# A decoder layer on eight cores: first loads on two queues and one early cast, more filler matmuls, PE waits placed earlier, and an Exp issued ahead

## The chip, the cores and the metric

The kernel runs on the 8 cores of one Trainium2 chip. Each core computes one batch element of 4096 tokens on its own; no data passes between the cores. The metric is the device time of the slowest core in microseconds (us). In the profile PE is TensorE (matmuls; PEld its weight loads), DVE is VectorE, ACT is ScalarE, POOL is GpSimd, and SP is SyncE, which only issues transfers here. ACT and POOL issue transfers too, each on a queue of its own.

## The reference, cut to what matters

```python
xn = rms_norm(h, mix_norm[l])
proj = jnp.einsum("bsd,dp->bsp", xn, w_in[l]) + b_in[l]
q, k, v, cb, cc, cx, ga, gc = jnp.split(proj, splits, axis=-1)
attn = sliding_window_attention(q, k, v, sinks[l])
conv = cb * causal_depthwise_conv(cc * cx, conv_w[l])
merged = (jax.nn.sigmoid(ga) * jnp.einsum("bsc,cd->bsd", attn, w_attn_branch[l])
          + jax.nn.sigmoid(gc) * jnp.einsum("bsc,cd->bsd", conv, w_conv_branch[l]))
h = h + jnp.einsum("bsd,de->bse", merged, w_out[l])
hn = rms_norm(h, ffn_norm[l])
up = causal_depthwise_conv(jnp.einsum("bsd,df->bsf", hn, w_up[l]), ffn_conv_w[l])
gate, val = jnp.split(up, 2, axis=-1)
h = h + jnp.einsum("bsf,fd->bsd", jax.nn.silu(gate) * val, w_down[l])
return rms_norm(h, final_norm)
```

The model width is 1024, there is one layer, and the attention window is 128 tokens.

## The kernel before

Each core works on 8 tiles (t = 0 to 7) of 512 tokens; a tile has 4 subtiles of 128 tokens. A first loop over the tiles does the mixer (attention, short convolution, gates, output projection), a second loop does the feed-forward part. All weights of one loop lie in SBUF as bf16: POOL's casting transfers bring them from float32 in HBM (`load_mixer(n)` for load n of the mixer), and tile 0 of the mixer runs while they come in. Every engine has its own program, written out in order by hand; semaphores tie them together.

**The start.** SP issues the loads of the four x subtiles of tile 0 (`load_x(0, s)`) with two small constants among them (`cbf` with the identity for transposes, `cst`). ACT issues the load of `gm`, the norm weights (4 KB). For each subtile ACT takes the sum of squares (L615), POOL makes the reciprocal root in two instructions (`root`, L999 and L1007), DVE (s = 0, 1, L873) or ACT (s = 2, 3, L630) scales the rows into `xsb`, PE transposes them (`turn_x0`, L486) and DVE copies them out of PSUM into `nT` times `gm` (`x0_turned`, L855). The first projections are done in halves of 256 tokens (`project_half`, L495), 8 halves of 8 matmuls. Ahead of this and between the transposes PE does matmuls on zeros (`warm(n)`, L474), which only keep it busy: 18, then 2 after the first transpose and 3 after the second.

**A tile of the mixer.** PE projects q in four items, k (L382), then v subtile by subtile (L528, 32 matmuls of 128 columns), then the scores of block 0 (L401), then for each of four blocks c: cx, cc, cb (L382), the product of probabilities and values (`pv`, L424) and the next block's scores. PSUM has 8 banks; `psum_order` is the list in which uses take them in turn, and `bank_free(key)` waits for whoever emptied the use 8 places earlier. `scores_ready(t, qb)` does these waits for the scores and for cx; for block 0 it stands within v, ahead of the fourth subtile, together with the wait for ACT's copy of k (`qk_done`). ACT copies q and k out of PSUM with bias (L694, L699), takes Exp of the scores (L651), copies cx (L708), and later takes the gates' Sigmoid (L724). Exp and Sigmoid live in different tables of ACT, and each change is an ACT_TABLE_LOAD that the compiler puts ahead of the first use. DVE masks the probabilities (L810), multiplies cc and cx (L901), does the convolution (L908, L913, L919) and normalises the attention rows.

**The first and the last tile** (`turned(t)`) transpose attention rows on PE (`turn_attn`, L434; ACT copies them out in `turned_rows`, L657); in the others SP does it by transfer. The x rows of tile 1 are loaded once the last but one mixer weight load has landed, are scaled by DVE (L820), and SP transposes them by transfer (L1157) into `nT` for tile 1.

Of the kernel before, what the change touches and what calls it, by code (L numbers as in the profile page):

```python
# [64 lines left out]
def psum_order(ntiles):  # L65

    order = [("nx", 0, s) for s in range(NSUB)]
    for t in range(ntiles):
        order.extend([("q", t, g) for g in range(4)])
        order.extend([("k", t), ("v", t)])  # L70

        def scores(qb):
            for pc in ([1] if (t == 0 and qb == 0) else [0, 1]):
                for kv in range(2):
                    order.append(("sc", t, qb, pc, kv))
        scores(0)
        turned = t == 0 or t == ntiles - 1
        for c in range(4):
            order.extend([("cx", t, c), ("cc", t, c)])
            if turned and c > 0:  # L80
                order.append(("at", t, c - 1))
            order.extend([("cb", t, c), ("p0", t, c), ("p1", t, c)])
            if c < 3:
                scores(c + 1)
        order.extend([("ga", t, 0), ("gc", t, 0)])
        if turned:
            order.append(("at", t, 3))
        order.extend([("ga", t, 1), ("gc", t, 1), ("ab", t, 0), ("vb", t, 0), ("ab", t, 1), ("vb", t, 1)])
        for c in range(2, 8):
            order.extend([("ga", t, c), ("gc", t, c), ("ab", t, c), ("vb", t, c)])  # L90
        for s in range(NSUB):
            order.extend([("wo", t, s, 0), ("wo", t, s, 1)])
# [21 lines left out]
def build_nc(ntiles):  # L114
# [15 lines left out]
    with ExitStack() as ctx:  # L130
# [27 lines left out]
        rcp = sb("rcp", [128, 8], F32)  # L158
        mhalf = sb("mhalf", [128, 1], F32)
# [52 lines left out]
        sk_done = newsem("sk_done")  # L212
        sq_done = newsem("sq_done")
# [155 lines left out]
        def tensor_program(pe):  # L369
# [15 lines left out]
            def scores_ready(t, qb):  # L385

                if qb == 0:
                    pe.wait_ge(qk_done, 5 * t + 5)
                    if t > 0:
                        pe.wait_ge(kvh_done, 2 * t - 1)  # L390
                for pc in ([1] if (t == 0 and qb == 0) else [0, 1]):
                    for kv in range(2):
                        bank_free(pe, ("sc", t, qb, pc, kv))
                bank_free(pe, ("cx", t, qb))
# [106 lines left out]
            warm(2)  # L501
            turn_x0(1)
            warm(3)
# [10 lines left out]
            for t in range(ntiles):  # L514
# [8 lines left out]
                bank_free(pe, key)  # L523
                for s in range(NSUB):
                    if s == 3:
                        scores_ready(t, 0)
# [18 lines left out]
                project(t, 19)  # L545
                if turned(t):
                    turn_attn(t, 3)
                project(t, 21)
# [60 lines left out]
        def scalar_program(act):  # L609
# [67 lines left out]

            act.dma_start(out=cst[:, C_GM:C_G1], in_=cst_d[:, C_GM:C_G1]).then_inc(gm_in, 16)
            act.wait_ge(set_done, 4)
# [8 lines left out]
            for t in range(ntiles):  # L688
                for g in range(4):
                    key = ("q", t, g)  # L690
                    act.wait_ge(*full(key))
                    if t > 0:
                        act.wait_ge(*full(("sc", t - 1, 3, 1, 1)))
                    act.activation(out=QT[:, g, :], in_=bank(key), func=AF.Identity, bias=cc(C_BIAS + ITEMS[g][2]),  # L694
                                   scale=1.0).then_inc(qk_done, 1)
                act.wait_ge(*full(("k", t)))
# [17 lines left out]
                for c in range(8):  # L714
                    if turned(t) and c == 1:
                        turned_rows(t, 3)
# [4 lines left out]
                    for i, kind in enumerate(("ga", "gc")):  # L721
# [3 lines left out]
                                       bias=cc(C_BIAS + ITEMS[18 + 3 * c + i][2]), scale=1.0).then_inc(sig_done, 1)  # L725
                    if 0 < t < L and 1 <= c <= 4:
                        x_square(t + 1, c - 1)
# [41 lines left out]
        def vector_program(dve):  # L769
# [99 lines left out]
            for s in range(NSUB):  # L869
# [5 lines left out]
                else:  # L875
                    x0_turned(s - 2)
            x0_turned(2)
            x0_turned(3)
# [98 lines left out]
        def gpsimd_program(pool):  # L977
# [52 lines left out]
            pool.memset(PT[0][:, 0:512], 0.0).then_inc(zero_done, 1)  # L1030
            root("x", 0, 0)
            load_mixer(0)
# [105 lines left out]
        def sync_program(sp):  # L1138
# [58 lines left out]
            load_x(0, 1)  # L1197
            sp.dma_start(out=cbf[:], in_=cbf_d).then_inc(cbf_in, 16)
            load_x(0, 2)
            load_x(0, 3)  # L1200
# [162 lines left out]
```

## Time and profile before

| | us |
|---|---|
| median of 3 runs | 1681.65 |
| lowest and highest | 1681.08, 1812.45 |
| the profiled execution | 1681.02 |
| its span on the slowest core (core 0) | 1679.5 |
| its span on the fastest core (core 6) | 1676.8 |
| PE busy | 1659.6 (99%) |
| DVE, ACT, POOL busy | 960.4, 689.6, 531.9 |

The span runs from the first to the last instruction of a core; the time of a run is a little longer. PE is busy nearly all the time, so a change can act only on the few places where PE waits or runs at a lower clock, and the rows below show these places.

### The profile page before, as it was taken

To read this page: it belongs to the slowest core of one execution; us is meant where nothing else is said; L and a number is where in the kernel's file an instruction comes from. 1 tells how busy PE (TensorE), PEld (TensorE's weight loads), DVE (VectorE), ACT (ScalarE), POOL (GpSimd) and SP (SyncE) were. 2 spreads that over 40 slices of the span, in tenths; PEclk is the share of its full clock that TensorE was granted. 3 is DMA by queue.
4 is the path that set the end of the run, shared out by engine and by line. 5 is a ranking of instruction groups with operands and counts; after the bars stand their busy time and mean duration, and the time that the engine had idled before them with its cause. 6 is when DMAs were issued, how large, how long until landed. Compare 5 with 4: busy or idle time off the path is not lost.

```text
span 1679.5 us, 28623 instructions; the slowest of 8 cores (1676.8 to 1679.5 us)
## 1 busy us (share of the span) xinstructions
PE 1659.6 (99%) x8387; PEld 766.0 (46%) x8387; DVE 960.4 (57%) x1422; ACT 689.6 (41%) x1388; POOL 531.9 (32%) x906
## 2 busy tenths in 40 slices
PE   8999999999999999999999999999999999999998
PEld 5444444444444444444444444444444444444444
DVE  3546564645455464537728647467376485574672
ACT  4344343434434343425515435345154253352451
POOL 4131304141312313135414324234144143342441
PEclk9999999999999999999999999999999999999999
DMA  9981321304040413689921130120221201201201
GB/s 177 168 225 40 95 70 51 111 18 143 7 151 14 124 41 85 105 150 196 145 73 53 26 100 2 51 76 1 64 64 26 78 23 39 89 1 51 76 1 51
DMA packets 115481, 128.47 MB, mean 76 GB/s; under 512 B 79232, under 2 KB 79488, under 8 KB 115328
## 3 DMA queue, kind: packets, MB, share of 16 engines
q1 hardware_dynamic: 99408, 95.96, 19.6%
q0 software_dynamic: 15632, 30.41, 11.7%
q8 instruction: 71, 1.16, 0.3%
q14 instruction: 82, 0.67, 0.1%
q10 hardware_dynamic: 288, 0.27, 0.0%
HBM read 96.21 MB, written 41.94 MB: 82 GB/s over the span
## 4 chain that ended last, share of the span: by engine, by line
PE 95%; DVE 2%; issue 1%; DMA 1%; ACT 1%; DVEq 0%; POOL 0%; POOLq 0%; ACTq 0%
PE ps L592 36%; PE ps L382 24%; PE ps L465 18%; PE ps L442 7%; PE ps L563 3%; PE ps L569 3%; PE ps L528 1%; PE ps L401 1%; PE ps L424 1%; DVE s_tmp L913 1%; PE ps L495 1%; DMA s_W<-wst 0%; DVE s_CX L901 0%; ACT s_PT L651 0%; PE ps L453 0%
## 5 line engine op out<-in xcount | busy, mean ns | idle before, releaser
L592 PE MATMUL ps<-s_hnT,s_W 128*128 128x512 bf16 x2816 | 609.1, 379 | 0.0
L955 DVE SCALAR_TENSOR_TENSOR s_tmp<-ps,s_cst,s_tmp 128x511 f32<-128x511 f32 x704 | 478.2, 743 | 117.6 <-POOL s_tmp L1116 102.1
L382 PE MATMUL ps<-s_nT,s_W 128*128 128x512 bf16 x2080 | 469.3, 379 | 1.6 <-DVE s_AC L919 0.8
L592 PEld LDWEIGHTS ps<-s_hnT,s_W 128*128 128x128 bf16 x2816 | 275.6, 98 | 332.1
L749 ACT ACTIVATE s_tmp<-ps,s_cst 128x512 f32<-128x512 f32 x352 | 241.1, 687 | 224.2 <-PE ps L592 216.7
L382 PEld LDWEIGHTS ps<-s_nT,s_W 128*128 128x128 bf16 x2080 | 198.3, 98 | 253.9 <-issue 25.3
L1108 POOL TENSOR_TENSOR s_actT<-s_tmp,s_tmp 128x512 bf16<-128x512 f32 x176 | 224.5, 1276 | 126.1 <-ACT s_tmp L736 126.1
L929 DVE TENSOR_TENSOR s_tmp<-ps,s_tmp 128x512 f32<-128x512 f32 x128 | 88.5, 692 | 193.4 <-PE ps L563 182.4
L1067 POOL TENSOR_TENSOR s_mergedT<-s_tmp,s_tmp 128x512 bf16<-128x512 f32 x64 | 102.3, 1599 | 219.8 <-DVE s_tmp L929 219.8
L724 ACT ACTIVATE s_tmp<-ps,s_cst 128x512 f32<-128x512 f32 x128 | 87.1, 687 | 183.6 <-PE ps L382 183.5
L615 ACT ACTIVATE s_tmp<-s_X 128x1024 bf16<-128x1024 f32 x31 | 32.8, 1057 | 244.1 <-DVE s_X L967 244.1
L999 POOL TENSOR_SCALAR s_va<-s_ss 128x1 f32<-128x1 f32 x95 | 23.3, 245 | 339.5 <-ACT s_tmp L615 247.8
L967 DVE TENSOR_TENSOR s_X<-ps,s_X 128x512 f32<-128x512 f32 x62 | 42.5, 692 | 139.8 <-PE ps L465 138.7
L736 ACT ACTIVATE s_tmp<-s_tmp 128x512 f32<-128x512 f32 x176 | 110.6, 628 | 28.0 <-DVE s_tmp L955 27.9
L1116 POOL TENSOR_TENSOR s_tmp<-s_tmp,s_fx 128x2 f32<-128x2 f32 x308 | 59.7, 195 | 193.3 <-ACT s_tmp L749 191.5
L442 PE MATMUL ps<-s_W,s_mergedT 128*128 128x512 bf16 x512 | 111.8, 379 | 0.0
L615 ACT ACTIVATE s_PT<-s_X 128x1024 bf16<-128x1024 f32 x60 | 63.2, 1053 | 95.6 <-DVE s_X L866 93.0
L651 ACT ACTIVATE s_PT<-ps 128x512 bf16<-128x512 f32 x126 | 65.1, 602 | 79.7 <-PE ps L401 79.6
L465 PE MATMUL ps<-s_W,s_actT 128*128 128x512 bf16 x378 | 91.9, 379 | 0.0
L973 DVE SCALAR_TENSOR_TENSOR s_X<-s_X,s_rs,s_G 128x1024 f32<-128x1024 f32 x31 | 39.8, 1284 | 84.4 <-POOL s_rs L1007 84.4
L465 PE MATMUL ps<-s_WDq,s_actT 128*128 128x512 bf16 x315 | 78.3, 379 | 0.0
L1057 POOL COPY s_cxh<-s_CX 128x2 f32<-128x2 f32 x32 | 6.5, 202 | 225.3 <-DVE s_CX L901 225.3
(106 smaller groups left out, 1303.1 us busy)
## 6 DMA issues: line engine op xcount, KB each, us to landing
s_X<-x SPq DMA_DIRECT2D x32, 512.0 KB, 8.1
h<-s_X SPq DMA_DIRECT2D x32, 512.0 KB, 2.6
s_X<-h SPq DMA_DIRECT2D x32, 512.0 KB, 7.8
out<-s_X SPq DMA_DIRECT2D x31, 512.0 KB, 2.6
s_W<-wst POOLq DMA_DIRECT2D x23, 512.0 KB, 13.9
s_W<-wst POOLq DMA_DIRECT2D x12, 768.0 KB, 35.0
hn<-s_xsb SPq DMA_DIRECT2D x32, 256.0 KB, 2.3
s_W<-wres POOLq DMA_DIRECT2D x2, 1024.0 KB, 67.3
```

The costliest lines, as they stand in the source:

```text
L382: ins = pe.matmul(bank(key), ap[:, kc * 128:(kc + 1) * 128], nT[:, kc, :], start=kc == 0, stop=kc == 7)
L442: ins = pe.matmul(bank(key), mergedT[:, kc, s * 128:(s + 1) * 128], W[:, NI_MIX + kc, hh * 512:(hh + 1) * 512], start=kc == 0, stop=kc == 7)
L465: ins = pe.matmul(bank(key), actT[:, j, s * 128:(s + 1) * 128], ap[:, hh * 512:(hh + 1) * 512], start=j == 0, stop=j == 21)
L592: ins = pe.matmul(bank(key), W[:, m, kc * 128:(kc + 1) * 128], hnT[:, kc, :], start=kc == 0, stop=kc == 7)
L615: act.activation(out=junk, in_=src, func=AF.Square, scale=1.0 / 32.0, accum_out=ss[:, col:col + 1]).then_inc(sq_done, 1)
L724: act.activation(out=tmp[(2 * c + i) % 6][:], in_=bank(key), func=AF.Sigmoid, bias=cc(C_BIAS + ITEMS[18 + 3 * c + i][2]), scale=1.0).then_ ...
L736: act.activation(out=tmp[2 * j % 6][:], in_=tmp[2 * j % 6][:], func=AF.Silu).then_inc(silu_done, 1)
L749: act.activation(out=tmp[m % 6][:], in_=bank(key), func=AF.Identity, scale=cc(C_FW + m * 3 + 2)).then_inc(fa_done, 1)
L929: dve.tensor_tensor(out=x[:], in0=bank((kind, t, c)), in1=x[:], op=ALU.mult).then_inc(gm_done, 1)
L955: dve.scalar_tensor_tensor(out=a[:, lo:T], in0=bank(("up", t, m))[:, 0:T - lo], scalar=cc(C_FW + m * 3 + kk), in1=a[:, lo:T], op0=ALU.mult ...
L1067: pool.tensor_tensor(out=mergedT[:, c, :], in0=tmp[2 * c % 6][:], in1=tmp[(2 * c + 1) % 6][:], op=ALU.add).then_inc(mg_done, 1)
L1108: pool.tensor_tensor(out=actT[:, j, :], in0=tmp[2 * j % 6][:], in1=tmp[(2 * j + 1) % 6][:], op=ALU.mult).then_inc(act_done, 1)
```

## The change

It has five parts.

1. **Loads of x.** The second and fourth subtile of tile 0 are loaded over ACT's queue, the second ahead of `gm`. SP's queue has the first and third, with `cbf` between them.
2. **First cast.** POOL issues `load_mixer(0)` ahead of the first `root`.
3. **Fillers and DVE's order.** 9 and 6 filler matmuls in place of 2 and 3; DVE does `x0_turned(0)` before it scales the second subtile.
4. **PE's waits around v.** `scores_ready(t, 0)` stands ahead of all of v; only the wait for k's copy stays ahead of the fourth subtile. In the first and last tile the fourth `turn_attn` comes after the projection of ga 1 (item 21), with ACT's copy and the bank order to match.
5. **An Exp ahead.** In tiles 1 to 7 ACT does an Exp of one column into a new buffer `tab` after the third copy of q, with a semaphore of its own.

```diff
-        order.extend([("ga", t, 0), ("gc", t, 0)])
+        order.extend([("ga", t, 0), ("gc", t, 0), ("ga", t, 1)])
         if turned:
             order.append(("at", t, 3))
-        order.extend([("ga", t, 1), ("gc", t, 1), ("ab", t, 0), ("vb", t, 0), ("ab", t, 1), ("vb", t, 1)])
+        order.extend([("gc", t, 1), ("ab", t, 0), ("vb", t, 0), ("ab", t, 1), ("vb", t, 1)])
...
             def scores_ready(t, qb):
 
-                if qb == 0:
-                    pe.wait_ge(qk_done, 5 * t + 5)
-                    if t > 0:
-                        pe.wait_ge(kvh_done, 2 * t - 1)
+                if qb == 0 and t > 0:
+                    pe.wait_ge(kvh_done, 2 * t - 1)
...
             turn_x0(0)
-            warm(2)
+            warm(9)
             turn_x0(1)
-            warm(3)
+            warm(6)
...
                 bank_free(pe, key)
+                scores_ready(t, 0)
                 for s in range(NSUB):
                     if s == 3:
-                        scores_ready(t, 0)
+                        pe.wait_ge(qk_done, 5 * t + 5)
...
                 project(t, 19)
+                project(t, 21)
                 if turned(t):
                     turn_attn(t, 3)
-                project(t, 21)
                 project(t, 22)
...
+            act.dma_start(out=X[:, 1, :], in_=x_d[128:256, :]).then_inc(x_in[1], 16)
             act.dma_start(out=cst[:, C_GM:C_G1], in_=cst_d[:, C_GM:C_G1]).then_inc(gm_in, 16)
+            act.dma_start(out=X[:, 3, :], in_=x_d[384:512, :]).then_inc(x_in[3], 16)
...
+                    if t > 0 and g == 2:
+                        if t > 1:
+                            act.wait_ge(tab_done, t - 1)
+                        act.activation(out=tab[:], in_=mhalf[:, 0:1], func=AF.Exp).then_inc(tab_done, 1)
...
                 for c in range(8):
-                    if turned(t) and c == 1:
-                        turned_rows(t, 3)
...
+                        if turned(t) and (c, i) == (1, 0):
+                            turned_rows(t, 3)
...
                     dve.tensor_scalar(out=xsb[s][:], in0=X[:, s, :], scalar1=rs[:, s:s + 1], scalar2=0.0,
                                       op0=ALU.mult, op1=ALU.add).then_inc(x0v_done, 1)
-                else:
-                    x0_turned(s - 2)
-            x0_turned(2)
-            x0_turned(3)
+                x0_turned(s)
...
+            load_mixer(0)
             root("x", 0, 0)
-            load_mixer(0)
...
             load_x(0, 0)
-            load_x(0, 1)
             sp.dma_start(out=cbf[:], in_=cbf_d).then_inc(cbf_in, 16)
             load_x(0, 2)
-            load_x(0, 3)
```

The start of DVE's program, before and then with the change (`xsb_79` and `xsb_80` are the first and second subtile before, `xsb_80` and `xsb_81` after):

```order
L873 TENSOR_SCALAR s_xsb_79<-s_X,s_rs 128x1024 [waits rs_done,x_in0]
L873 TENSOR_SCALAR s_xsb_80<-s_X,s_rs 128x1024 [waits rs_done,x_in1]
L855 TENSOR_TENSOR s_nT<-ps,s_cst 128x8x128 [waits gm_in,bank_full0]
L855 TENSOR_TENSOR s_nT<-ps,s_cst 128x8x128 [waits gm_in,bank_full1]
L855 TENSOR_TENSOR s_nT<-ps,s_cst 128x8x128 [waits gm_in,bank_full2]
```

```order
L880 TENSOR_SCALAR s_xsb_80<-s_X,s_rs 128x1024 [waits rs_done,x_in0]
L862 TENSOR_TENSOR s_nT<-ps,s_cst 128x8x128 [waits gm_in,bank_full0]
L880 TENSOR_SCALAR s_xsb_81<-s_X,s_rs 128x1024 [waits rs_done,x_in1]
L862 TENSOR_TENSOR s_nT<-ps,s_cst 128x8x128 [waits gm_in,bank_full1]
L862 TENSOR_TENSOR s_nT<-ps,s_cst 128x8x128 [waits gm_in,bank_full2]
```

The copy of the first transpose now stands between the two scalings. The v stage of tile 1 on PE, from the last matmuls of k to the scores, before and then with the change:

```order
L382 MATMUL ps<-s_nT,s_W 128x512 x7
L528 MATMUL ps<-s_W,s_nT 128x128 [waits h_done]
L528 MATMUL ps<-s_W,s_nT 128x128 x23
L528 MATMUL ps<-s_W,s_nT 128x128 [waits qk_done,kvh_done,h_done]
L528 MATMUL ps<-s_W,s_nT 128x128 x7
L401 MATMUL ps<-s_QT,s_KT 128x512 x4
```

```order
L384 MATMUL ps<-s_nT,s_W 128x512 x7
L529 MATMUL ps<-s_W,s_nT 128x128 [waits h_done,kvh_done,qk_done]
L529 MATMUL ps<-s_W,s_nT 128x128 x23
L529 MATMUL ps<-s_W,s_nT 128x128 [waits qk_done]
L529 MATMUL ps<-s_W,s_nT 128x128 x7
L401 MATMUL ps<-s_QT,s_KT 128x512 x4
```

The group of waits ahead of the last eight matmuls of v has moved to the first, and one wait on `qk_done` stays. On ACT the same stretch of tile 1 reads as follows, before and then with the change:

```order
L694 ACTIVATE s_QT<-ps,s_cst 128x512 [waits bank_full2,bank_full0]
L694 ACTIVATE s_QT<-ps,s_cst 128x512 [waits bank_full3,bank_full0]
L699 ACTIVATE s_KT<-ps,s_cst 128x512 [waits bank_full4,kvh_done]
L651 ACTIVATE s_PT_76<-ps 128x512 [waits bank_full6,sq_done]
L651 ACTIVATE s_PT_76<-ps 128x512 [waits bank_full7,sq_done]
```

```order
L697 ACTIVATE s_QT<-ps,s_cst 128x512 [waits bank_full2,bank_full0]
L702 ACTIVATE s_tab<-s_mhalf 128x1
L697 ACTIVATE s_QT<-ps,s_cst 128x512 [waits bank_full3,bank_full0]
L706 ACTIVATE s_KT<-ps,s_cst 128x512 [waits bank_full4,kvh_done]
L652 ACTIVATE s_PT_77<-ps 128x512 [waits bank_full6,sq_done]
L652 ACTIVATE s_PT_77<-ps 128x512 [waits bank_full7,sq_done]
```

The one-column Exp stands between the third and the fourth copy of q.

## Rows read from the trace of the kernel before

**Rows 1.** The page: busy us, share of the span and instructions of each engine

```profile
PE 1659.6 (99%) x8387; PEld 766.0 (46%) x8387; DVE 960.4 (57%) x1422; ACT 689.6 (41%) x1388; POOL 531.9 (32%) x906
```

**Rows 2.** PE's waits, core 0, whole span: total us, times, longest

```profile
PE ps L424 <- DVE s_CX L901: 3.0, 7, 0.5
PE ps L528 <- issue: 2.2, 7, 0.4
...
PE ps L495 <- DMA s_W<-wst: 1.6, 1, 1.6
PE ps L486 <- DVE s_xsb L873: 1.4, 1, 1.4
...
PE ps L382 <- DVE s_AC L919: 0.8, 2, 0.4
...
PE ps L434 <- DVE s_arow L797: 0.3, 1, 0.3
```

**Rows 3.** Stretches: us; busy PE, PEld, DVE, ACT, POOL; PE clock, DMA share, GB/s

```profile
14.00:16.00 2.00, 0.92 (x5) 0.68 (x6) 0.19 (x1) 1.89 (x4) 1.43 (x3) 0.57 1.08 182
...
22.00:24.00 2.00, 2.00 (x20) 1.79 (x19) 0.00 (x0) 0.50 (x1) 2.00 (x4) 1.00 1.13 157
```

**Rows 4.** Pieces of the chain that ended last: start us, us, what

```profile
17.80 1.71 PE ps L495 x8
...
26.02 1.73 PE ps L382 x8
...
110.84 0.15 issue
```

**Rows 5.** One stretch, columns as in Rows 3: the weight loading of tile 0

```profile
16.00:85.00 69.00, 68.92 (x437) 36.77 (x436) 32.39 (x57) 24.99 (x41) 18.25 (x28) 0.96 1.08 168
```

**Rows 6.** Timeline, core 0, from tile 0 to tile 1: start us, us, what

```profile
101.96 1.06 ACT L615 ACTIVATE s_PT<-s_X 128x1024 bf16<-128x1024 f32 x1 [2.18 <-DMA s_X<-x]
...
110.99 8.79 PE L382 MATMUL ps<-s_nT,s_W 128*128 128x512 bf16 x40
```

**Rows 7.** PE's waits of the whole span, core 1

```profile
PE ps L382 <- DMA s_nT<-s_xsb: 0.4, 1, 0.4
```

**Rows 8.** Timeline of tile 1, core 0: start us, us, what

```profile
119.94 0.69 ACT L699 ACTIVATE s_KT<-ps,s_cst 128x512 bf16<-128x512 f32 x1 [1.04 <-PE ps L382]
...
121.50 0.61 PE L528 MATMUL ps<-s_W,s_nT 128*128 128x128 bf16 x8 [0.38 <-issue]
...
122.56 1.28 ACT L651 ACT_TABLE_LOAD   x1 [1.94 <-PE ps L401]
...
126.02 1.23 DVE L810 TENSOR_TENSOR s_PT<-s_PT,s_cbf 128x2048 bf16<-128x2048 bf16 x1 [3.05 <-ACT s_PT L651]
127.16 0.75 DVE L901 SCALAR_TENSOR_TENSOR s_CX<-ps,s_cst,s_tmp 128x512 f32<-128x512 f32 x1
...
128.40 0.64 PE L424 MATMUL ps<-s_Vt,s_PT 128*128 128x65 bf16 x16 [0.47 <-DVE s_CX L901]
```

**Rows 9.** Timeline of the start, core 0: start us, us, what

```profile
2.13 6.66 PE L474 MATMUL ps<-s_PT,s_ones 128*64 128x512 bf16 x18 [2.13 <-POOL s_PT L1030]
...
5.57 1.06 ACT L615 ACTIVATE s_xsb<-s_X 128x1024 bf16<-128x1024 f32 x1 [2.50 <-DMA s_X<-x]
...
7.73 2.18 POOL L981 DMA_DIRECT2D s_W<-wst  x3
...
8.22 1.06 ACT L615 ACTIVATE s_xsb<-s_X 128x1024 bf16<-128x1024 f32 x1 [1.51 <-DMA s_X<-x]
...
11.05 0.88 DVE L873 TENSOR_SCALAR s_xsb<-s_X,s_rs 128x1024 bf16<-128x1024 f32 x1 [2.34 <-POOL s_rs L1007]
...
11.86 2.34 DVE L855 TENSOR_TENSOR s_nT<-ps,s_cst 128x1024 bf16<-128x1024 bf16 x2
...
15.08 1.87 PE L495 MATMUL ps<-s_nT,s_W 128*128 128x256 bf16 x8 [1.63 <-DMA s_W<-wst]
```

**Rows 10.** Transfers issued in 0 to 60 us: count, KB, median us to landing

```profile
s_cst<-cst ACTq DMA_DIRECT2D x1, 4.0 KB, 5.1
```

More of the change, by code:

```diff
@@ L158, in build_nc @@
         rcp = sb("rcp", [128, 8], F32)
+        tab = sb("tab", [128, 1], F32)
         mhalf = sb("mhalf", [128, 1], F32)
@@ L212, in build_nc @@
         sk_done = newsem("sk_done")
+        tab_done = newsem("tab_done")
         sq_done = newsem("sq_done")
```

## The prediction

> **What bounds the kernel now.** I read the page first: PE is busy for 99% of the span [rows 1], so the kernel ends when PE's row of matmuls ends, and only PE's gaps and its clock can be gained. The list of PE's waits says where the gaps are [rows 2]. Four of its lines lie in the mixer loop: 3.0 us ahead of L424 (seven times, once in each of tiles 1 to 7), 2.2 us ahead of the fourth subtile of v (seven times), 0.8 us behind DVE's convolution (twice) and 0.3 us behind the attention rows of the last tile. The other two, 1.6 and 1.4 us, lie in the first 15 us. Then the clock: its mean is 0.57 in 14 to 16 us, so it fell there from 2.4 to 1.2 GHz, and 1.00 again in 22 to 24 [rows 3]. Before it fell, PE had been idle twice, for 1.4 us and then for 1.6 [rows 2], with little work between. At the low level (1.2 GHz) 8 matmuls of 256 columns take 1.71 us, as long as 8 of 512 at the full one, 1.73 [rows 4]; so a half projection costs 0.86 us too much there.
>
> The last thing to see is the passage into tile 1. The DMA engines are busy without a break through the weight loading, share 1.08 at 168 GB/s [rows 5]. The last x subtile of tile 1 lands only at 101.96; it is squared, scaled and sent through a transposing transfer, and PE starts tile 1 at 110.99 [rows 6]. The output projection ahead of that ends at 110.84 [rows 4], so PE comes 0.15 us early at most. On core 1 PE waits 0.4 us there for the transposes [rows 7]. So tile 1 starts at the later of two: PE's own arrival, and the end of a row of transfers. They are within half a microsecond of each other.
>
> **The steady part, tiles 1 to 7.** *The Exp ahead.* In tile 1 ACT loads the Exp table from 122.56 to 123.84, after the first scores are ready, and the four Exps, the mask (126.02), L901 (127.16 to 127.91) and PE's L424 at 128.40 follow one another; PE had been free since 127.93 [rows 8]. The early Exp moves the 1.28 us ahead of the fourth copy of q. That copy ends about half a microsecond later, and k's copy, which starts at 119.94 when PE has finished k, has over a microsecond of idle time ahead of it to take that up [rows 8]. The Exps start 1.28 us earlier, and the mask would end at 125.97 instead of 127.25. L901 then waits for the projection of cc, which PE ends at about 126.2, and ends at about 127.0, 0.9 us before PE gets to L424. So the whole stall goes: 7 x about 0.43 = 3.0 us. What is late next is PE itself: L424 stands four times in each tile and stalls in one of them only [rows 2]. L901 0.9 us earlier also covers the two stalls of 0.4 us behind the convolution of that block, 0.8 us. The bound below is zero, if another wait of that group ends last; above, nothing more is to be had.
>
> *The waits around v.* The fourth subtile starts 0.38 us late with the cause "issue" [rows 8]. K's copy had ended at 120.63, half a microsecond before PE was free, so I take the gap for the handling of seven waits in a row behind matmuls of 128 columns that are too short to cover it. At the start of v they stand behind 512-column matmuls, and such a group of waits costs nothing ahead of the other L424 [rows 2]. What they wait for there is done: the latest is the third copy of q, which PE projects two items earlier. One wait stays, so I take 2.0 of the 2.2 us, between 0 (if the copy of k is what ends it) and 2.2.
>
> *The moved transposes* of the first and last tile: 0.3 us [rows 2] and under 0.1 in tile 0, together 0.4. ACT has 1.7 us of the next projection to copy them.
>
> Sum: 3.0 + 0.8 + 2.0 + 0.4 = 6.2 us less; I take 5.9, as a few hundredths stay at each place.
>
> **The start.** Before, x0 and x1 follow each other in one queue: the squares start at 5.57 and 8.22 [rows 9]. On two queues they would share the engines. The row that says so is `gm`, 4 KB issued on ACT's queue together with x0: it took 5.1 us, to 6.2 us, so even it came in with x0 and not before [rows 10]. I therefore let both land when x1 does now, 8.2, plus what the early cast takes. At 168 GB/s [rows 5] its 256 KB are 1.6 us; half of it before x lands gives 0.8: both at about 9.0. The bounds are 7.5 (the engines weren't full with one queue) and 9.8. The Trainium skill's page "DMA: Bandwidth & Descriptors" (Issuing engines are not separate DMA queues) says that transfers run on the same 16 engines and interleave whichever engine issues them, and that more issuing engines save only the issue time; the row on `gm` agrees, and by it this part of the change brings no bandwidth.
>
> From the landing the chain is now serial: square 1.15, root 1.0, scaling 0.2 + 0.75, transposes 0.13 + 0.61, copy 0.1 + 1.2, second scaling 0.9 (DVE now does it after the copy), transposes 0.7, copy 1.3, and 0.3 to PE. That is 8.4 us, so the first half projection starts at 17.4, against 15.08 [rows 9]. POOL's second root waits behind two casts of 0.73 us each (2.18 for three, [rows 9]), which the copy covers. The second cast is issued 2.9 us later than now (11.3 against 8.5), but the engines have x2 and x3 to move meanwhile. From 17.4 at full clock the 64 matmuls are 64 x 0.108 = 6.9 us and two transposes 0.9: the end is at 25.2, against 26.02 now [rows 4]. The fillers cost nothing while they fit the gap: nine take 1.95 us at full clock, and the gap is about 2.2. But PE is idle from 8.8, when the 18 fillers are done [rows 9], to 11.9, longer than the gaps after which the clock fell before. If it has fallen, nine fillers take 3.8 us and hold the second transpose back by 1.9 us, and its copy and the six fillers follow late: the end is then at 27.4. Core 0 is thus between -0.8 and +1.4.
>
> An earlier end of that stage meets the row of transfers at 110.9, whose bytes are the same; a later one passes through. So the start is worth between 0 and +1.4 us; I take +0.5.
>
> **The sum**, against the profiled execution: 1681.02 - 5.9 + 0.5 = 1675.6. The median of the runs stands 0.6 above it, so I expect 1676.0 after rounding down a little.
>
> **The rivals.**
> - *A, late and cold start, 0.18.* x lands at 9.8 and the clock is low for the fillers and part of the 64 matmuls, up to four half projections more at 0.86 each: +2.5 to +4. For it: the long idle stretch at 8.8 to 11.9; against: 15 fillers hold PE busy after it. 1681.65 - 5.9 + 3 = 1678.8.
> - *B, the start reaches the end, 0.06.* The three queues move more together, x0 lands early, the clock stays up, and the transfers of tile 1 come 2 to 3 us earlier too. Against it: share 1.08 all the way [rows 5]. 1681.65 - 5.9 - 2.5 = 1673.2.
> - *C, the small stalls stay, 0.09.* The releasers are inferred. If v's gap ends with k's copy and another wait holds L424, only about 1 us goes: 1681.
> - *D, slower, 0.05.* The fillers are themselves the trap: with the clock down, 9 + 6 of them at 0.43 us stand between PE and its transposes, 6.4 us where 5 took 1.4 before. It decides once they and the half projections push the first stage's end beyond 26.0 + 5.9 = 31.9 us. That needs both transposes late and all 64 matmuls at 1.2 GHz (13.7 us), from 18 us on. 1681.65 + 1 = 1682.7. After 4 us of fillers without a gap I hold it unlikely: before, it came back within 7 us of the first half projection [rows 3, 9].
> - *The forecast, 0.62:* 1674 to 1678.
>
> **How the numbers follow.** The time is that of the forecast, 1676.0. The range of 1673.0 to 1680.0 takes in the forecast, A and part of B and C, about 0.83 in all. The forecast's own is 1674 to 1678. About 2%, 34 us, is what a measurement of this kernel can tell from no change, and no case comes near it, since PE's waits in [rows 2] sum to 9.3 us; so faster 0.01, same 0.97, slower 0.02, the last for something that no row shows.
>
> **What would show it.** In PE's waits, L424 behind L901 and the 0.8 us behind the convolution are gone, and v's gap is under 0.1 us each. An ACT_TABLE_LOAD stands ahead of the fourth copy of q in tiles 1 to 7. The squares of x0 and x1 follow each other directly from 8.2 to 9.8 us, and the first half projection starts near 17.4 and the first whole projection (k) between 25.2 and 27.4. PE starts tile 1 at about 111 to 112, with a wait for the transposes if it came early. If x0 lands near 5.5 my reading of the queues is wrong; if tile 1 starts before 109.5 on core 0, the transfers weren't a floor; if the span from the start of tile 1 to the end isn't about 5.9 shorter than 1568.5, the steady part is wrong.

## The result, and the profile after

| | before | after |
|---|---|---|
| median, us | 1681.65 | 1672.51 |
| the profiled execution | 1681.02 | 1673.18 |
| its span, slowest core | 1679.5 (core 0) | 1671.6 (core 6) |
| start of tile 1 on that core | 110.99 | 111.98 |
| from there to the end | 1568.5 | 1559.6 |
| PE busy | 1659.6 | 1657.4 |

The ratio of the times is 0.9948, with a 95% interval of 0.993 to 0.9965: about 9 us less, and within 2%, as forecast. But the forecast of 1676.0 was 3.5 us too high, and its range, 1673.0 to 1680.0, ends 0.5 us above the median. In some executions, one of the six after among them, the cores of a die ran at a lower clock and the time was several per cent longer; the medians count such executions, while the ratios, spans and starts in this document leave them out. The stretch from the start of tile 1 to the end is read off every core: it is 1559.6 to 1559.7 on all eight, and 1568.3 to 1568.5 before. It varies far less than the time does, so the comparisons below go by it.

The page after, busy time and share of each engine:

```profile
PE 1657.4 (99%) x8397; PEld 766.3 (46%) x8397; DVE 960.5 (57%) x1422; ACT 691.1 (41%) x1395; POOL 531.2 (32%) x906
```

PE's waits of the whole span after, on core 6: total us, times, longest.

```profile
PE ps L486 <- DVE s_xsb L880: 2.1, 1, 2.1
PE ps L442 <- DMA s_W<-wres: 1.4, 1, 1.4
PE ps L384 <- DVE s_AC L923: 0.6, 2, 0.4
```

Against [rows 2], both rows that occurred seven times are gone: the 3.0 us behind L901 and the 2.2 us ahead of v's fourth subtile. The one behind the attention rows is gone too. The one behind the convolution stays, with 0.6 us in place of 0.8. A wait for weights, ahead of the output projection, is new on this core.

The chain that ended last, core 6, around the start of tile 1: start us, us, what.

```profile
111.98 8.79 PE ps L384 x40
120.77 1.79 PE ps L529 x32
122.56 0.54 PE ps L401 x4
123.10 5.29 PE ps L384 x24
128.38 0.49 PE ps L424 x16
```

The same stretch before, core 0, in the same view:

```profile
119.78 1.34 PE ps L528 x24
121.12 0.38 issue
121.50 0.61 PE ps L528 x8
...
127.93 0.47 issue
128.40 0.64 PE ps L424 x16
```

This is the pair to learn from. V took 1.34 + 0.38 + 0.61 = 2.33 us and now takes 1.79, which is 0.54 less where the idle gap was 0.38. L424 took 0.47 + 0.64 = 1.11 and now takes 0.49: 0.62 less where the gap was 0.47. Both places gave back about 0.16 us more than the idle time that the list of waits names. The timeline shows where it comes from. Core 0 before, block 0 (whose L424 is in [rows 8]) and the L424 of block 1, and then core 0 after, block 0:

```profile
122.58 5.35 PE L382 MATMUL ps<-s_nT,s_W 128*128 128x512 bf16 x24
...
134.80 0.65 PE L424 MATMUL ps<-s_Vt,s_PT 128*128 128x65 bf16 x16
```

```profile
121.34 5.35 PE L384 MATMUL ps<-s_nT,s_W 128*128 128x512 bf16 x24
126.53 0.65 PE L424 MATMUL ps<-s_Vt,s_PT 128*128 128x65 bf16 x16
```

The 16 matmuls are no slower behind the stall: they take 0.64 us at 128.40 and 0.65 in both places without one, with a median of 192 ns each before in either block. What is lost is overlap. Without a stall the first of them starts 5.19 us after the first of the 24 ahead, 0.16 before the profile's end of the last of those (5.35). Behind the stall it starts 5.82 after, 0.63 later: the 0.47 of idle time, which is counted from that end, and the 0.16 of overlap. The chain gives an overlap to the earlier group, so its 0.49 is the 0.65 less 0.16, and its 0.64 is a group that overlapped nothing. The same holds for v's last 8 matmuls, 0.61 behind the gap against a quarter of 1.79 = 0.45.

Tile 1 on core 0 after, which answers to [rows 8]; the timeline, start us, us, what:

```profile
116.49 1.28 ACT L702 ACT_TABLE_LOAD   x1
117.78 0.20 ACT L702 ACTIVATE s_tab<-s_mhalf 128x1 f32<-128x1 f32 x1
119.24 0.69 ACT L706 ACTIVATE s_KT<-ps,s_cst 128x512 bf16<-128x512 f32 x1 [0.67 <-PE ps L384]
121.34 2.07 ACT L652 ACTIVATE s_PT<-ps 128x512 bf16<-128x512 f32 x4 [1.42 <-PE ps L401]
125.21 0.75 DVE L905 SCALAR_TENSOR_TENSOR s_CX<-ps,s_cst,s_tmp 128x512 f32<-128x512 f32 x1 [0.48 <-PE ps L384]
126.53 0.65 PE L424 MATMUL ps<-s_Vt,s_PT 128*128 128x65 bf16 x16
```

The table load stands ahead of the fourth copy of q; k's copy still has 0.67 us of idle time ahead of it. L905, which is L901 of before, ends at 125.96, 0.57 us ahead of L424. The column of Exp starts 0.01 us after the end of the load. The Trainium skill's page "ScalarE: Activation LUTs" (What ACT_TABLE_LOAD costs) adds a drain of about 1.38 us to a load of about 1.28; this trace agrees on the load and shows no such time behind it.

The start on core 0, which answers to [rows 9]:

```profile
7.68 1.06 ACT L616 ACTIVATE s_xsb<-s_X 128x1024 bf16<-128x1024 f32 x1 [3.67 <-DMA s_X<-x]
8.73 1.04 ACT L616 ACTIVATE s_xsb<-s_X 128x1024 bf16<-128x1024 f32 x1
11.12 0.61 PE L486 MATMUL ps<-s_cbf,s_xsb 128*128 128x128 bf16 x8 [2.71 <-DVE s_xsb L880]
14.33 1.06 ACT L616 ACTIVATE s_xsb<-s_X 128x1024 bf16<-128x1024 f32 x1 [4.46 <-DMA s_X<-x]
16.21 1.03 PE L495 MATMUL ps<-s_nT,s_W 128*128 128x256 bf16 x8 [0.18 <-issue]
25.36 1.89 PE L384 MATMUL ps<-s_nT,s_W 128*128 128x512 bf16 x8
```

The first two subtiles land close together: the second square follows the first without a wait. The first is squared 2.1 us later than before (5.57), and the second 0.5 later (8.73 against 8.22). The third pays most: its square starts at 14.33, after 4.46 us of waiting for the load, and on the eight cores at 13.1 to 14.7, where before it was 9.8 to 10.8. So the changed start isn't a faster one here. The first half projection begins at 15.9 to 18.6 us on the eight cores against 13.7 to 16.1 before, and k's at 24.4 to 26.5 against 23.2 to 25.9. In the list of transfers of 0 to 60 us, the load of `gm` took 6.3 us, 5.1 before [rows 10]:

```profile
s_cst<-cst ACTq DMA_DIRECT2D x1, 4.0 KB, 6.3
```

The Trainium skill's page "DMA: Bandwidth & Descriptors" (Issuing engines are not separate DMA queues) has transfers interleave on the same engines whoever issues them; these rows agree.

The clock, stretches of core 0 and then of core 6, columns as in [rows 3]:

```profile
12.00:14.00 2.00, 1.79 (x9) 0.68 (x8) 1.87 (x2) 0.00 (x0) 1.35 (x3) 1.00 0.87 166
```

```profile
12.00:14.00 2.00, 2.00 (x5) 0.81 (x6) 1.89 (x2) 0.00 (x0) 1.22 (x2) 0.50 1.01 219
16.00:18.00 2.00, 1.82 (x12) 0.99 (x11) 1.17 (x1) 1.88 (x3) 1.72 (x4) 1.00 1.10 164
```

On core 0 it stays at 2.4 GHz. On core 6 it is at 1.2 GHz through most of the nine fillers (they take 3.37 us there and 2.13 on core 0) and back before the half projections. In the profiled execution it fell in this way on cores 1, 3, 5 and 6.

### The profile page after: what moved, and what is told of

It is laid out like the page before. It is cut to its first block, busy times and chain, and to the rows that moved or that the text cites. A ratio compares the mean times of both kernels' runs of the same rounds, so it can differ in the third digit from the quotient of the medians.

```text
span 1671.6 us, 28656 instructions; the slowest of 8 cores (1668.8 to 1671.6 us)
## 1 busy us (share of the span) xinstructions
PE 1657.4 (99%) x8397; PEld 766.3 (46%) x8397; DVE 960.5 (57%) x1422; ACT 691.1 (41%) x1395; POOL 531.2 (32%) x906
## 3 DMA queue, kind: packets, MB, share of 16 engines
q8 instruction: 71, 1.16, 0.3%
## 4 chain that ended last, share of the span: by engine, by line
PE 97%; DMA 1%; DVE 1%; issue 0%; ACT 0%; POOL 0%; another core or an unknown queue 0%; SPq 0%; POOLq 0%; DVEq 0%; ACTq 0%
PE ps L593 36%; PE ps L384 26%; PE ps L465 18%; PE ps L442 7%; PE ps L564 3%; PE ps L570 3%; PE ps L401 1%; PE ps L529 1%; PE ps L424 1%; DMA s_X<-x 1%; PE ps L495 0%; PE ps L453 0%; DVE s_tmp L917 0%; DVE s_CX L905 0%; PE ps L434 0%
## 5 line engine op out<-in xcount | busy, mean ns | idle before, releaser
L442 PEld LDWEIGHTS ps<-s_W,s_mergedT 128*128 128x128 bf16 x512 | 49.9, 98 | 62.2 <-issue 1.9
```

The costliest lines, as they stand in the source:

```text
L442: ins = pe.matmul(bank(key), mergedT[:, kc, s * 128:(s + 1) * 128], W[:, NI_MIX + kc, hh * 512:(hh + 1) * 512], start=kc == 0, stop=kc == 7)
```

## The experiments

In all of them, "the stretch" is the time from the start of tile 1 to the end on the slowest core, and before it is 1568.5. The runs of the kernel before that shared their chip had medians of 1681.2 us (for `start_only`, `mixer_only`, `waits_only` and `exp_only`), 1681.26 (`k_wait_last`, `cc_wait_first` and `exp_after_k`) and 1680.87 (the rest).

### The start alone, and everything but the start

`start_only` is the kernel before with parts 1 to 3 of the change (its diff, without DVE's order, stands below, the last lines being SP's); `mixer_only` is the changed kernel with parts 1 to 3 undone.

```diff
-            warm(2)
+            warm(9)
...
-            warm(3)
+            warm(6)
...
+            act.dma_start(out=X[:, 1, :], in_=x_d[128:256, :]).then_inc(x_in[1], 16)
+            act.dma_start(out=X[:, 3, :], in_=x_d[384:512, :]).then_inc(x_in[3], 16)
...
+            load_mixer(0)
             root("x", 0, 0)
-            load_mixer(0)
...
-            load_x(0, 1)
...
-            load_x(0, 3)
```

> The kernel before with the new start alone (loads of x on two queues, first cast at once, 9 and 6 fillers, DVE's order). Both theories: from the start of tile 1 to the end 1568.5 us, unchanged. Theory 2: PE starts tile 1 between 110 and 112.5 us depending on the core, where the transfers end, however early PE ends the first projections, so the time is 1681 to 1682.5 us, 0 to 1 us above the kernel before. Rival (the start gains what the first projections gain): the time is 1 to 3 us below the kernel before.

> The changed kernel with the start of the kernel before (loads, first cast, fillers, DVE's order); the Exp ahead and the moved waits and transposes stay. Theory 1: from the start of tile 1 to the end 1559.6 us, as in the changed kernel. Theory 2 (the new start ends the transfers of tile 0 later and costs about 1 us on the slowest core): the time is about 1 us below that of the changed kernel, 1671.5 us against 1672.5, and PE starts tile 1 at most at 111.0 us on the slowest core. Rival to theory 2 (the new start helps): 1673 to 1675 us.

| | median, us | ratio, 95% | start of tile 1 | the stretch |
|---|---|---|---|---|
| start_only | 1681.28 | 1.0 (0.999 to 1.0009) | 111.08 | 1568.3 |
| mixer_only | 1672.40 | 0.9946 (0.9933 to 0.9959) | 111.44 | 1559.7 |

The start is worth nothing, in either company. The one microsecond by which tile 1 starts later after (111.98 against 110.99) is no cost of it: the five times behind the ratio spread over 2 us (1671.39 to 1673.43), and which core comes last, and by what, changes from one execution to the next. A core's span less its kernel's stretch gives its start of tile 1 in every execution. The mean over all cores and executions is 109.9 us before, 110.1 in `start_only`, 109.9 after and 109.7 in `mixer_only`. All of the gain comes from parts 4 and 5.

### Each half of the steady part alone

`waits_only` is the kernel before with part 4's waits around v (not the transposes); `exp_only` is the kernel before with part 5.

`waits_only`:

```diff
-                if qb == 0:
-                    pe.wait_ge(qk_done, 5 * t + 5)
-                    if t > 0:
-                        pe.wait_ge(kvh_done, 2 * t - 1)
+                if qb == 0 and t > 0:
+                    pe.wait_ge(kvh_done, 2 * t - 1)
...
+                scores_ready(t, 0)
...
-                        scores_ready(t, 0)
+                        pe.wait_ge(qk_done, 5 * t + 5)
```

`exp_only`:

```diff
+                    if t > 0 and g == 2:
+                        if t > 1:
+                            act.wait_ge(tab_done, t - 1)
+                        act.activation(out=tab[:], in_=mhalf[:, 0:1], func=AF.Exp).then_inc(tab_done, 1)
```

> The kernel before with PE's waits around v moved and nothing else. Theory 1 (a stall costs its gap and also makes the short matmuls behind it slower, as the 32 matmuls of v took 2.33 us with the gap and take 1.79 in the changed kernel): 0.45 to 0.54 us less in each of tiles 1 to 7, so from the start of tile 1 to the end 1568.5 becomes 1564.7 to 1565.3 us, and the time falls by 3.2 to 3.8 us. Rival (only the gap that the list of waits shows goes, 2.2 us in all): 1566.3 us, and 2.2 us less time. The stall of 0.47 us ahead of L424 stays in both.

> The kernel before with the Exp of one column issued ahead and nothing else. Theory 1: the stall ahead of L424 goes, 0.47 us a tile, with the slower burst behind it (0.64 against 0.48 us) and 0.08 us of the matmuls that follow: 0.7 us in each of seven tiles, from the start of tile 1 to the end 1568.5 becomes 1563.5 to 1564.2 us, time down by 4.3 to 5.0 us. Rival (only the gap goes): 3.0 us less, 1565.5 us. The gap of 0.38 us within v stays in both.

| | median, us | ratio, 95% | the stretch | less |
|---|---|---|---|---|
| waits_only | 1677.56 | 0.9979 (0.997 to 0.9988) | 1565.1 | 3.4 |
| exp_only | 1675.94 | 0.9968 (0.9955 to 0.998) | 1563.5 | 5.0 |

Pieces of the chain of `exp_only`, core 5: v's gap is there, and L424 (L426 in this kernel) has none.

```profile
119.86 1.34 PE ps L530 x24
121.20 0.38 issue
121.58 0.61 PE ps L530 x8
...
128.01 0.48 PE ps L426 x16
```

One of PE's waits in `waits_only`, core 4: the stall behind L901 (L900 here) is whole, at 3.4 us against 3.0.

```profile
PE ps L422 <- DVE s_CX L900: 3.4, 7, 0.6
```

The two expectations speak of a slower burst behind the stall. Their sizes held; the burst is the lost overlap of the section above.

The halves don't touch each other. 3.4 + 5.0 = 8.4, and the whole change has 8.9. The moved transposes weren't run alone, but the traces hold their share. In the last tile on core 0, PE needs 42.62 us before from the L424 of the last block to the output projection, and 42.15 after. That is 0.47 less, at the one place where the wait for the attention rows stood:

```profile
708.90 0.38 PE L434 MATMUL ps<-s_cbf,s_arow 128*128 128x128 bf16 x4 [0.31 <-DVE s_arow L797]
```

Again it is the idle 0.31 and 0.16 of overlap.

### Where v's gap comes from

The prediction put the gap down to seven waits in a row behind matmuls too short to cover them. `waits_late` is the changed kernel with six of them just ahead of the third subtile, so behind the same short matmuls; only the wait for k's copy stays ahead of the fourth.

```diff
-                scores_ready(t, 0)
                 for s in range(NSUB):
+                    if s == 2:
+                        scores_ready(t, 0)
                     if s == 3:
                         pe.wait_ge(qk_done, 5 * t + 5)
```

> The changed kernel with the group of waits ahead of the third subtile of v; the wait for the copy of k stays ahead of the fourth. Theory 1 (the gap came from handling the group behind matmuls of 128 columns, whoever had released them long before): it comes back, 0.38 us and a slower burst behind it, so v takes about 2.3 us instead of 1.79 and from the start of tile 1 to the end 1559.6 becomes 1562.5 to 1563.3 us. Rival (the copy of k ended the gap): the group costs nothing there, 1559.6 us, and v stays at 1.79.

It took 1672.29 us, ratio 0.9949 (0.9935 to 0.9962), the stretch 1559.8. Its chain on core 7:

```profile
119.84 1.79 PE ps L530 x32
```

The group is free there, so its handling isn't the price, and that theory fell. Nor is the wait for k's copy by itself, which stands alone ahead of the fourth subtile and costs nothing. What is left is the two together. In the group of before, k's wait stands *first*. The theory is then one of order. PE comes to the group while its earlier matmuls still run, and stands at k's wait until the copy is done (120.63 in tile 1 [rows 8]). Only then can it go through the six others one by one, and PE's matmuls run out at 121.12, before it is through at 121.50. Two kernels test that. Both are the kernel before. `k_wait_last` changes nothing but the order of waits within one group.

`k_wait_last`:

```diff
-                if qb == 0:
-                    pe.wait_ge(qk_done, 5 * t + 5)
-                    if t > 0:
-                        pe.wait_ge(kvh_done, 2 * t - 1)
+                if qb == 0 and t > 0:
+                    pe.wait_ge(kvh_done, 2 * t - 1)
...
                 bank_free(pe, ("cx", t, qb))
+                if qb == 0:
+                    pe.wait_ge(qk_done, 5 * t + 5)
```

`cc_wait_first` puts the late wait of the other group, for the bank that L901 releases, ahead of the rest. It is an added wait: the old one still stands at the end, where its bank is free by then.

```diff
                     project(t, 8 + 3 * c)
+                    if c < 3:
+                        bank_free(pe, ("cx", t, c + 1))
                     pv_ready(t, c)
```

> The kernel before, with one thing changed: within the group of waits ahead of the fourth subtile of v, the wait for k's copy stands last instead of first. Theory (order): PE's sequencer runs ahead, stands at the late wait for k's copy (it ends near 120.6 in tile 1), and only then handles the six other waits one by one; with k's wait last these are done while PE is still busy. Then v takes 1.79 us with no gap in tiles 1 to 7, the span from the start of tile 1 to the end is about 1565.1 instead of 1568.5, and the time about 1677.6. Rival (place): any group of seven waits ahead of the fourth subtile costs, wherever k's wait stands in it: the gap of 0.38 and 1568.5 stay, time 1681.

> The kernel before, with one thing changed: in the group of waits ahead of L424 the late one, for the bank that L901 releases, also stands first. Theory (order): the other waits of that group are then handled only behind the late one, so the idle time ahead of L424 in tiles 1 to 7 grows from 0.47 us by 0.3 to 0.5, the span from the start of tile 1 to the end from 1568.5 to between 1570.5 and 1572, and the time to about 1683.5. Rival: the order of waits has no price of its own, the gap is 0.47 and the span 1568.5, time 1681.

| | median, us | ratio, 95% | the stretch |
|---|---|---|---|
| k_wait_last | 1677.93 | 0.9981 (0.9971 to 0.9991) | 1565.1 |
| cc_wait_first | 1688.46 | 1.004 (1.0025 to 1.0055) | 1575.1 |

The chain of `k_wait_last`, core 1: v is whole and L424's stall is as it was.

```profile
120.06 1.79 PE ps L528 x32
...
127.67 0.51 issue
128.19 0.64 PE ps L424 x16
```

One line in another place of the same group gives all of the 3.4 us that moving the group gave. The other way round, in the timeline of `cc_wait_first`, core 0 (L903 is L901 of before):

```profile
126.90 0.74 DVE L903 SCALAR_TENSOR_TENSOR s_CX<-ps,s_cst,s_tmp 128x512 f32<-128x512 f32 x1
128.85 0.64 PE L424 MATMUL ps<-s_Vt,s_PT 128*128 128x65 bf16 x16 [1.19 <-issue]
...
135.62 0.64 PE L424 MATMUL ps<-s_Vt,s_PT 128*128 128x65 bf16 x16 [0.31 <-issue]
142.36 0.64 PE L424 MATMUL ps<-s_Vt,s_PT 128*128 128x65 bf16 x16 [0.27 <-issue]
```

and in its waits:

```profile
PE ps L424 <- issue: 12.9, 20, 1.3
```

From the end of L903 (127.64) to L424 it is 1.21 us, where before it is 0.49 (127.91 to 128.40 [rows 8]). Behind the late wait stand ten others as the code is written, so 0.72 us more is about 0.07 each. In the second and third blocks it is eight others and 1.03 and 1.00 us from the end of L903, again 0.06 to 0.07 each. Behind k's copy stood six: from 120.63 to 121.50 are 0.87 us, 0.38 more than 0.49 (0.06 each), and in tiles 3 to 5 the copy's end and the fourth subtile are 0.78 apart (0.05 each). The order theory holds in direction and mechanism. Its expectation was too low in size: the stretch grew by 6.6 us and not by 2 to 3.5. In tile 1 of core 0 the first block lost 0.72 us and not 0.3 to 0.5, and the second and third, which had no gap before, lost 0.37 and 0.20, while the fourth gained 0.23.

### Where exactly the Exp stands

```diff
-                    if t > 0 and g == 2:
-                        if t > 1:
-                            act.wait_ge(tab_done, t - 1)
-                        act.activation(out=tab[:], in_=mhalf[:, 0:1], func=AF.Exp).then_inc(tab_done, 1)
...
+                if t > 0:
+                    if t > 1:
+                        act.wait_ge(tab_done, t - 1)
+                    act.activation(out=tab[:], in_=mhalf[:, 0:1], func=AF.Exp).then_inc(tab_done, 1)
```

> The changed kernel with the one-column Exp issued behind k's copy instead of behind the third copy of q. Theory: the table load then runs from about 120.7 to 122.0 in tile 1, still done before the first scores are (122.5), and no copy of q or k is pushed back; the span from the start of tile 1 to the end is 1559.7 as in the changed kernel and the time 1672.5, so the exact place of the Exp does not matter. Rival (k's copy is a part of what PE waits for): a k copy that is 0.3 us or more earlier takes something more off, span below 1559.2.

It took 1671.92 us, ratio 0.9944 (0.9926 to 0.9962), the stretch 1559.7 (1559.6 to 1559.8 on the eight cores). Timeline, core 0:

```profile
118.38 0.69 ACT L702 ACTIVATE s_KT<-ps,s_cst 128x512 bf16<-128x512 f32 x1 [0.76 <-PE ps L384]
119.09 1.28 ACT L707 ACT_TABLE_LOAD   x1
120.49 2.06 ACT L652 ACTIVATE s_PT<-ps 128x512 bf16<-128x512 f32 x4
```

Neither of the two places costs anything: in both, the load is over when the scores come. Here it is just over (120.37 us; the first Exp starts 0.54 us after the first of the score matmuls, as in the changed kernel).

### The passage into tile 1

Three kernels ask whether a faster start would bring anything. `one_queue` is the changed kernel with all four x subtiles on SP's queue again. `fill_old_start` is the changed kernel with the old loads, cast and DVE order, but 9 and 10 fillers in place of 2 and 3. `g2_first` is the changed kernel with SP's load of another constant, G2, issued ahead of tile 1's x rows and not behind them.

`one_queue`:

```diff
-            act.dma_start(out=X[:, 1, :], in_=x_d[128:256, :]).then_inc(x_in[1], 16)
...
-            act.dma_start(out=X[:, 3, :], in_=x_d[384:512, :]).then_inc(x_in[3], 16)
...
+            load_x(0, 1)
...
+            load_x(0, 3)
```

`fill_old_start`, besides the lines in which `mixer_only` undoes loads, cast and DVE order:

```diff
-            warm(6)
+            warm(10)
```

`g2_first`, ahead of the load of tile 1's rows and taken out behind it:

```diff
+                    if t == 0:
+                        sp.dma_start(out=G2[:], in_=cst_d[:, C_G2:C_G2 + D]).then_inc(g2_in, 16)
```

> The changed kernel with the four x subtiles on SP's queue again, as before (x0, x1, cbf, x2, x3); first cast at once, fillers and DVE's order as changed. The two queues made x0 and x1 land together: here x0 is squared at 5 to 6.5 us and x1 2 us later, instead of 7.7 and 8.7 on core 0, and the first half projection starts at 14 to 15.5 us instead of 16.2 to 18.6, the whole projection of k at 22 to 24 us instead of 24.4 to 26.5. Theory 2 (transfers set the start of tile 1): the time stays within 1 us of the changed kernel, 1671.7 to 1673.3, and PE waits longer at the passage, up to 2 us. Rival (PE's arrival sets it): 1 to 2.5 us less, 1670 to 1671.5.

> The changed mixer with the start of the kernel before, but 9 and 10 fillers in the two gaps, so that TensorE's clock stays at 2.4 GHz. The 64 matmuls of the half projections end at 22.5 to 24 us instead of 23.8 to 26.6. Theory 2 (transfers set the start of tile 1): the time is that of the same kernel with 2 and 3 fillers, 1672.4, within 0.8 us, and PE waits at the passage. Rival: the 1.5 to 3 us of the start reach the end, 1669.5 to 1671.

> The changed kernel with the load of G2 (512 KB) ahead of the x rows of tile 1 on SP's queue instead of behind them. PE's own work isn't touched. Theory 2 (the landing of the x rows sets the start of tile 1): the last x subtile of tile 1 lands 1.5 to 2 us later, and PE starts tile 1 at 110.5 to 113.5 us with a wait for the transposes of 0.5 to 1.7 us on most cores; the time rises by about 1 us, to 1673 to 1674.5. Rival (PE's arrival sets it): unchanged, 1672.5.

| | median, us | ratio, 95% | start of tile 1 | the stretch |
|---|---|---|---|---|
| one_queue | 1672.16 | 0.9948 (0.9934 to 0.9961) | 110.81 | 1559.7 |
| fill_old_start | 1672.72 | 0.9949 (0.9935 to 0.9963) | 111.91 | 1559.7 |
| g2_first | 1673.55 | 0.9955 (0.9939 to 0.997) | 112.23 | 1559.7 |

The timeline of `one_queue`, core 2:

```profile
5.62 1.06 ACT L616 ACTIVATE s_xsb<-s_X 128x1024 bf16<-128x1024 f32 x1 [2.56 <-DMA s_X<-x]
8.23 1.06 ACT L616 ACTIVATE s_xsb<-s_X 128x1024 bf16<-128x1024 f32 x1 [1.46 <-DMA s_X<-x]
14.01 1.03 PE L495 MATMUL ps<-s_nT,s_W 128*128 128x256 bf16 x8 [0.18 <-issue]
18.60 0.61 PE L486 MATMUL ps<-s_cbf,s_xsb 128*128 128x128 bf16 x8 [3.55 <-ACT s_xsb L631]
```

On one queue the first subtile is back at 5.6 us here, and the first half projection begins at 14.0 where the changed kernel has 15.9 on this core. It doesn't last on core 2: PE then waits 3.5 us for the next subtiles and comes to k at 25.8. Over the eight cores k starts at 23.0 to 25.8 us, where the changed kernel has 24.4 to 26.5. The third square starts at 11.6 to 12.9, between before's and the changed kernel's, which points to both the early cast and the two queues as what holds that subtile back; no run has either alone. The time is the same. In `fill_old_start` all cores come to k at 23.3 to 24.5 us (23.2 to 25.9 before). Five of them then wait 0.8 to 2.2 us for weights ahead of the output projection; core 6, in its waits:

```profile
PE ps L442 <- DMA s_W<-wres: 2.2, 1, 2.2
```

And in `g2_first`, where the transfers themselves are held up, PE waits for the transposed rows, core 3:

```profile
PE ps L384 <- DMA s_nT<-s_xsb: 1.3, 1, 1.3
```

That wait is 0.8 to 1.8 us on seven cores, against 0.3 at most after. The kernel's time is about 1 us longer by the medians, which the intervals don't separate. The mean start of tile 1 over all cores and executions does separate it: 110.9 us in `g2_first` (110.6 to 111.1 in its three), 109.9 after (109.5 to 110.5 in its five), 109.6 in `one_queue` and 109.7 in `fill_old_start`. So PE's lead is taken away by the transfers, and a delay of the transfers is seen in PE's waits and in the start of tile 1 at once.

No version here is clearly better than the changed kernel: `mixer_only`, `one_queue`, `waits_late` and `exp_after_k` all lie within 0.6 us of it.

## Why the prediction missed

The step that failed is the pricing of the steady terms, 5.9 us in sum where the runs gave 8.9. Each was priced at the idle time in the list of waits and bounded by it.

*The Exp ahead: right in mechanism, mis-sized.* "So the whole stall goes: 7 x about 0.43 = 3.0 us" and "above, nothing more is to be had" is the term that failed most. `exp_only` measured 5.0. The idle time of 3.0 was only what the list names. To it come 7 x 0.16 = 1.1 us of lost overlap, and about 0.1 in the block behind (its 24 matmuls take 5.39 us in before's chain in tile 2 of core 0, and 5.30 after), 0.7 in seven tiles. With 0.2 from the convolution the sum is 5.0. L905 ends 0.57 us ahead of L424, not 0.9.

*The waits around v: outcome right, cause and size wrong.* "I take the gap for the handling of seven waits in a row behind matmuls of 128 columns" fell with `waits_late`. It is the late wait at the head of the group, as `k_wait_last` shows. The term of 2.0 measured 3.4: the 2.2 us of idle time and again 7 x 0.16 of overlap. The prediction had excluded k's copy since it ended half a microsecond before PE was free. But a wait that ends early enough for itself can still be too late for those behind it.

*The convolution: wrong.* "L901 0.9 us earlier also covers the two stalls" priced 0.8 us at full, and PE still waits 0.6 in the same two tiles (on core 0, 0.21 and 0.42 us, where it was 0.35 and 0.41). PE comes earlier as well, so DVE gains no lead: in tile 6 of core 0, counted from v's first matmul, DVE starts the convolution's last step (L919) 1.14 us earlier than before, and PE comes to its wait 1.16 us earlier.

*The transposes: right in mechanism.* The wait behind the attention rows is gone. The last tile was priced at its idle 0.3 and gave 0.47; the share of tile 0, under 0.1, lies ahead of the stretch and no run shows it.

*The steady sum.* 5.9 forecast, 8.9 measured. With that in place of 5.9, and nothing for the start, 1681.65 - 8.9 = 1672.8, against 1672.51.

*The start: value within its bounds, partly by luck.* The first two subtiles land in the 7.5 to 9.8 given, and k starts at 25.36 on core 0 (25.2 to 27.4). But two errors cancel in it. The first half projection came at 16.2 instead of 17.4 there (15.9 to 18.6 on the eight cores), as the subtiles landed earlier than 9.0. From it to k it took 9.15 us instead of 7.8, as the third and fourth subtiles came late: "but the engines have x2 and x3 to move meanwhile" was wrong, with the third squared at 14.33 instead of 10.70 before, and PE waited 0.9 us for them. "I take +0.5" was within 0 to +1.4; `start_only` makes it 0. The clock did what the prediction feared on four cores and not on core 0, and the time doesn't show it.

*The floor at tile 1: right.* `fill_old_start` and `g2_first` show it from both sides. It is not one transfer: on core 6 after, PE was held 1.4 us by a weight load and then not at all by the transposes.

*The rivals.* A (late and cold start) lost, as x landed earlier than its 9.8 and the half projections ran at full clock. B (a faster start reaches the end) lost; its 1673.2 lies nearest to the result of all cases, for a reason that didn't happen. C (the small stalls stay) lost, but its premise, that k's copy has a part in v's gap, was half of the truth. D (the fillers as a trap) lost: on core 6 nine fillers took 3.37 us and held back the second transpose, yet k began at 25.73.

*The range.* Its low end rested on "nothing more is to be had" above the idle times of [rows 2]. That bound was false, and a wrong bound is worse than a wrong estimate.

## What to carry to other kernels

Price a stall on PE by comparing the time from start to start with that of the same stretch where there is none, and not by the listed idle time, which leaves out the overlap that is lost with it; here it was 60 to 65% of what removing these two stalls gave. In a group of waits on one engine, put the one that comes true last at the end, or take the early ones out and ahead: here one line's place was worth 3.4 us of 1681, and a late wait put at the head of another group cost 6.6. Before work goes into a start, look for what meets it further on: here a k one to two microseconds earlier vanished at the next row of transfers. And look at every subtile that shares the queue: loading the first two at once, with a cast ahead of them, cost the third 3.6 us on core 0.

## What the runs showed of the hardware

- Waits in a row on PE aren't free behind a late one: about 0.05 to 0.07 us each, where the same waits ahead of it cost nothing that shows.
- Groups of matmuls in a full row overlap by about 0.16 us in the profile (24 of 512 columns last 5.35 us and the next group starts after 5.19). A stall costs that overlap beside its idle time, 0.63 us for a listed 0.47; the matmuls behind it are no slower (0.64 and 0.65 us for 16 of 65 columns).
- The clock didn't follow the length of the idle time. On core 0 PE stood still for 2.71 us ahead of the first transpose and stayed at 2.4 GHz; on core 6 it stood for 2.1 us at the same place and fell to 1.2 GHz. Cores 4 and 5 stood for 3.12 and 3.09 us; core 4 kept the clock and core 5 lost it. What decides between them these runs don't show.
- Inside the third and fourth blocks of a tile, the changed kernel still has about 0.2 us: in the chain the 24 matmuls take 1.83 + 0.07 + 3.61 us there, as before, and 5.30 in the block ahead. No run was made on it. In `cc_wait_first`, where PE comes to the fourth block later, it is gone there (5.19 us from the first of the 24 to L424, against 5.42 before), which points to a wait for something with a pace of its own; what that is stays open.
